# A ring of 24 weight slabs in two halves of one expert each, with working buffers carved out of it

### Which function is being tuned?

```python
def reference(x, mem, positions, ...):
    h = rmsnorm(x, g_mix)
    u = h @ w_in
    y_mla = mla_attention(...)
    y_conv = conformer_conv(...)
    x = x + concatenate([y_mla, y_conv]) @ w_out
    x = x + memory_cross_attention(rmsnorm(x, g_xattn), rmsnorm(mem, g_mem), w_xq, w_xkv, w_xo)
    x = x + moe_ffn(rmsnorm(x, g_ffn), w_router, b_router, w_up, b_up, w_down, b_down)
    return rmsnorm(x, g_final)

def moe_ffn(h, ...):
    logits = t @ w_router + b_router
    top_val, top_idx = lax.top_k(logits, 4)
    gates = jax.nn.softmax(top_val)
    # for each expert e, over the tokens that chose it:
    up = xb @ w_up[e] + b_up[e]                  # 1024 -> 2048
    glu, lin = minimum(up[:, :1024], 7), clip(up[:, 1024:], -7, 7)
    y = (glu * sigmoid(1.702 * glu) * (lin + 1)) @ w_down[e] + b_down[e]
    # out[token] += gate * y
```

### What does the change do?

The ring gets 24 slabs, in two halves of 12; expert e always takes the half e mod 2. A load for expert e waits only for expert e - 2's use of the same slabs. To make room the residual buffer and the value buffer become slabs 23 and 22, router scratch moves into them and into other buffers, the sigmoid and the activation are written over the up columns that were transposed (U_sb), the output tiles and the final gain lie in slabs 2 and 0, and the DMA descriptor scratch is set to 1 KB. Router constants are set later by GpSimd, after the cross-attention. The second half of w_xo is loaded at an earlier point (after "s13") into slabs 20 and 21. Before the last trunk job all of expert 0 and ten of the twelve slabs of expert 1 are issued. The special loading of expert 0 and expert 1 (`first_up_half`, `load_second_down`) is gone, and TensorE's waits are written for the halves.

```diff
-RING, LOADS, CYCLE = 20 // GROUP, 12 // GROUP, 5
-TURNS = (E - 2) // CYCLE - 1
+SLABS = 12
...
-        ring = sb("ring", 20 * SLAB)
+        ring = sb("ring", 2 * SLABS * SLAB)
...
-        wxo_sb = slab(4, 4).rearrange("p (k n) -> p k n", k=KT)
+        wxo_sb = slab(18, 4).rearrange("p (k n) -> p k n", k=KT)
+        buf_v = slab(22)
+        buf_x = slab(23)
-        buf_x = sb("buf_x", TT * D)
-        buf_v = sb("buf_v", TT * D)
...
-        gfin = buf_v[:, 0:D]
+        gfin = slab(0)[:, 0:D]
...
+        rt = buf_v[:, 0:256]
+        gates2 = buf_v[:, 256:256 + TT * P].rearrange("p (a s) -> p a s", a=TT)
+        before = buf_v[:, 512:512 + P]
+        sel32 = buf_v[:, 640:640 + 2 * E]
+        e_base = buf_v[:, 704:704 + 2 * E]
+        e_row = e_base[:, E:2 * E]
...
-        out_sb = buf_x[:, :].rearrange("p (a n) -> p a n", a=TT)
+        out_sb = slab(2).rearrange("p (a n) -> p a n", a=TT)
...
+        by_column = U_sb.rearrange("p (j s t) -> p j s t", j=KT, s=2)
+        sig = by_column[:, :, 0, :]
+        actT = by_column[:, :, 1, :]
         xg = buf_m[:, 0:512].rearrange("p (k s) -> p k s", k=KT)
-        sig = buf_m[:, 512:1024].rearrange("p (j t) -> p j t", j=KT)
-        actT = buf_m[:, 1024:1536].rearrange("p (j t) -> p j t", j=KT)
-        y_sb = buf_m[:, 1536:2048]
-        rt = buf_v[:, D + 808:2 * D]
+        y_sb = buf_m[:, 512:1024]
...
+        def starts(e):
+
+            return (0, 2, 4) if WIDE_FROM <= e < WIDE_TO else range(UPS + DOWNS)
+
+        def transfers_into(e, i):
+
+            return sum(1 for q in range(e % 2, e + 1, 2) if i in starts(q))
...
             wait_drained(sp, "s13")
             sp.dma_start(wout_sb, w_out[0].rearrange(kp, p=P)).then_inc(loaded["wout"], 16)
+            w_xo_v = w_xo[0].rearrange(kp, p=P)
+            sp.dma_start(wxo_sb[:, 4:8, :], w_xo_v[:, 4:8, :]).then_inc(loaded["wxo1"], 16)
             wait_drained(sp, "xk3")
...
             wait_drained(sp, "w11")
-            sp.dma_start(wxo_sb, w_xo[0].rearrange(kp, p=P)).then_inc(loaded["wxo"], 16)
+            load_up(0, 0, 2)
+            load_up(0, 0, 3)
             wait_drained(sp, "xq3")
-            load_up(1, LOADS, 2)
-            load_up(1, LOADS, 3)
+            sp.dma_start(wxo_sb[:, 0:4, :], w_xo_v[:, 0:4, :]).then_inc(loaded["wxo0"], 16)
+            load_up(1, 1, 2)
             wait_drained(sp, "xv3")
             load_up(0, 0, 0)
             load_up(0, 0, 1)
             wait_drained(sp, "xo3")
-            load_up(1, LOADS, 0)
-            load_up(1, LOADS, 1)
+            load_up(1, 1, 0)
+            load_up(1, 1, 1)
             wait_drained(sp, "wo12")
             sp.wait_ge(zeroed, 1)
             for h in range(2):
                 sp.dma_start(y_sb[h * 64:h * 64 + E, :], b_down[0, :, h * BANK:(h + 1) * BANK]).then_inc(loaded["bdown"], 16)
-            load_up(0, 0, 2)
-            load_up(0, 0, 3)
-            sp.dma_start(gfin, g_final.rearrange("(a n) -> a n", a=1).broadcast_to([P, D])).then_inc(loaded["late"], 16)
-
-            wait_drained(sp, "meta")
+            load_up(1, 1, 3)
+            load_down(1, 1, 0)
+            wait_full(sp, "gT")
+            load_down(1, 1, 1)
...
-            n1 = last_block(0)
-
-
-            def load_second_down(part, half, signal):
+            def load_slab(w, e, p, i, part, half, signal):
 
                 lo = part * WIDE + half * SLAB
-                sp.dma_start(slab(slot_of(LOADS + UPS + part) * GROUP + half), down_v[1, :, lo:lo + SLAB]).then_inc(signal, 16)
-
-            for part in range(DOWNS):
-                sp.wait_ge(first_slabs, n1 * 2 + (part + 1))
-                load_second_down(part, 0, head_in[part])
-            for part in range(DOWNS):
-                sp.wait_ge(up_steps, n1 * UPS + (part + 1))
-                load_second_down(part, 1, group_in[slot_of(LOADS + UPS + part)])
...
+            def load_expert(e, p):
 
                 n2 = last_block(e - 2)
+                for i in range(UPS):
+                    sp.wait_ge(up_steps, n2 * UPS + (i + 1))
+                    if e == E - 2 and i == UPS - 1:
+                        load_slab(up_v, e, p, i, i, 0, late_up_in)
+                        load_slab(up_v, e, p, i, i, 1, slabs_in[p][i])
+                    else:
+                        load_up(e, p, i)
                 for i in range(DOWNS):
-                    sp.wait_ge(up_steps, n2 * UPS + (DOWNS + i + 1))
-                    load_up(e, j * LOADS, i)
-                sp.wait_ge(down_steps, n2 * DOWNS + 1)
-                load_up(e, j * LOADS, DOWNS)
-                sp.wait_ge(down_steps, n2 * DOWNS + 2)
-
-            def load_wide(w, e, at, i):
-
-                slot = slot_of(at + i)
-                sp.dma_start(slab(slot * GROUP, 2 * GROUP), w[e, :, i * WIDE:(i + 2) * WIDE]).then_inc(group_in[slot], 16)
-
-            def load_expert_wide(e, j):
+                    sp.wait_ge(down_steps, n2 * DOWNS + (i + 1))
+                    load_down(e, p, i)
+
+            def load_four(w, e, p, i, part):
+
+                lo = part * 2 * WIDE
+                sp.dma_start(slab(p * SLABS + i * 4, 4), w[e, :, lo:lo + 2 * WIDE]).then_inc(slabs_in[p][2 * i], 16)
+
+            def load_expert_wide(e, p):
 
                 n2 = last_block(e - 2)
-                sp.wait_ge(up_steps, n2 * UPS + UPS)
-                load_wide(up_v, e, j * LOADS, 0)
+                for i in range(2):
+                    sp.wait_ge(up_steps, n2 * UPS + 2 * (i + 1))
+                    load_four(up_v, e, p, i, i)
                 sp.wait_ge(down_steps, n2 * DOWNS + DOWNS)
-                load_wide(up_v, e, j * LOADS, 2)
-                n1 = last_block(e - 1)
-                sp.wait_ge(up_steps, n1 * UPS + DOWNS)
-                slot = slot_of(j * LOADS + UPS)
-                sp.dma_start(slab(slot * GROUP, 2 * GROUP), down_v[e]).then_inc(group_in[slot], 16)
-
-            def load_slab(w, e, at, i, part, half, signal):
-
-                lo = part * WIDE + half * SLAB
-                sp.dma_start(slab(slot_of(at + i) * GROUP + half), w[e, :, lo:lo + SLAB]).then_inc(signal, 16)
-
-            def load_expert_whole(e, j):
-
-                load_expert(e, j)
-                if e == E - 2:
-                    at = j * LOADS
-                    load_slab(up_v, e, at, UPS - 1, UPS - 1, 0, late_up_in)
-                    load_slab(up_v, e, at, UPS - 1, UPS - 1, 1, group_in[slot_of(at + UPS - 1)])
-                else:
-                    load_up(e, j * LOADS, UPS - 1)
-                n1 = last_block(e - 1)
-                for i in range(DOWNS):
-                    sp.wait_ge(up_steps, n1 * UPS + (i + 1))
-                    load_down(e, j * LOADS, i)
-
-            for e in range(2, 2 + CYCLE):
-                if e < WIDE_FROM:
-                    load_expert_whole(e, e)
-                else:
-                    load_expert_wide(e, e)
-            with sp.Fori(1, TURNS) as turn:
-                for j in range(2, 2 + CYCLE):
-                    load_expert_wide(turn * CYCLE + j, j)
-            for j in range(2, 1 + CYCLE):
-                e = TURNS * CYCLE + j
-                if e < WIDE_TO:
-                    load_expert_wide(e, j)
-                else:
-                    load_expert_whole(e, j)
-            at = (1 + CYCLE) * LOADS
+                load_four(down_v, e, p, 2, 0)
...
+            for e in range(2, WIDE_FROM):
+                load_expert(e, e % 2)
+            with sp.Fori(WIDE_FROM // 2, WIDE_TO // 2) as turn:
+                for p in range(2):
+                    load_expert_wide(turn * 2 + p, p)
+            for e in range(WIDE_TO, E - 1):
+                load_expert(e, e % 2)
             n2, n1 = last_block(E - 3), last_block(E - 2)
 
             for i in range(DOWNS):
-                sp.wait_ge(up_steps, n2 * UPS + (DOWNS + i + 1))
-                load_up(E - 1, at, i)
+                sp.wait_ge(up_steps, n2 * UPS + (i + 1))
+                load_up(E - 1, 1, i)
+            for q in range(2):
+                for k in range(2):
+                    if q == 0:
+                        sp.wait_ge(up_steps, n2 * UPS + (DOWNS + k + 1))
+                    load_slab(up_v, E - 1, 1, DOWNS + k, DOWNS + k, q, last_up_in[q][k])
+                if q == 0:
+                    sp.wait_ge(down_steps, n2 * DOWNS + 1)
+                    load_down(E - 1, 1, 0)
+            sp.wait_ge(up_steps, n1 * UPS + 1)
+            sp.dma_start(gfin, g_final.rearrange("(a n) -> a n", a=1).broadcast_to([P, D])).then_inc(loaded["late"], 16)
             sp.wait_ge(down_steps, n2 * DOWNS + DOWNS)
-            for k in range(2):
-                load_slab(up_v, E - 1, at, DOWNS + k, DOWNS + k, 0, last_up_in[0][k])
-            sp.wait_ge(up_steps, n1 * UPS + 1)
-            load_down(E - 1, at, 0)
-            for k in range(2):
-                load_slab(up_v, E - 1, at, DOWNS + k, DOWNS + k, 1, last_up_in[1][k])
-            sp.wait_ge(up_steps, n1 * UPS + 2)
             for q in range(2):
```

(233 more changed lines are left out.)

### What did one profiled run look like?

The page is one execution under the profiler, slowest core; times in us unless marked ns, Lnnn a source line. Parts: engine busy times, 40 slices in busy tenths (PEclk is TensorE's granted clock), DMA queues, the critical chain, the costliest instruction groups (busy, mean ns, idle before and its releaser), DMA issues.

```text
span 1152.1 us, 16029 instructions
## 1 busy us (share of the span) xinstructions
PE 1130.9 (98%) x5376; PEld 502.2 (44%) x5377; DVE 358.9 (31%) x933; ACT 221.7 (19%) x429; POOL 85.2 (7%) x206
## 2 busy tenths in 40 slices
PE   9999999999999999999999999999999999999999
PEld 6785487653333333333333333333333333333333
DVE  6898413232222222222222222222222222222223
ACT  5321213121111121111111111111111111111113
POOL 2990000000000000000000000000000000000000
PEclk9999999999999999999999999999999999999999
DMA  9464336389999999999999999999999999999995
GB/s 364 188 272 176 146 146 282 156 347 429 429 435 431 427 433 433 427 432 433 396 421 437 437 422 433 437 432 423 437 437 424 431 437 433 424 426 429 424 426 244
DMA packets 28821, 437.76 MB, mean 380 GB/s; under 512 B 4017, under 2 KB 4657, under 8 KB 12017
## 3 DMA queue, kind: packets, MB, share of 16 engines
q1 hardware_dynamic: 27920, 436.10, 89.4%
q10 hardware_dynamic: 864, 1.14, 0.3%
HBM read 436.18 MB, written 1.05 MB: 379 GB/s over the span
## 4 chain that ended last, share of the span: by engine, by line
PE 77%; DMA 20%; SPq 1%; ACT 1%; issue 0%; DVE 0%; ACTq 0%; DVEq 0%
PE bank L1813 28%; DMA ring<-in_w_up_dram 20%; PE bank L1858 16%; PE total L1773 4%; PE bank L1760 4%; PE bank L1452 2%; PE bank L1471 2%; PE bank L1866 2%; PE bank L1683 2%; PE bank L1462 2%; PE bank L1767 1%; PE bank L1617 1%; PE total L1617 1%; DMA ring<-in_w_in_dram 1%; PE bank L1911 1%; PE bank L1576 1%
## 5 line engine op out<-in xcount | busy, mean ns | idle before, releaser
L1813 PE MATMUL bank<-ring,buf_m 128*64 128x512 f32 (+1 forms) x2192 | 465.2, 581 | 13.4 <-DMA ring<-in_w_up_dram 13.3
L1813 PEld LDWEIGHTS bank<-ring,buf_m 128*64 128x64 f32 x2192 | 156.9, 138 | 316.1 <-issue 286.4
L1858 PE MATMUL bank<-ring,buf_m 128*64 128x512 f32 x1056 | 239.9, 595 | 0.0
L1343 DVE COPY buf_f<-bank 128x512 f32<-128x512 f32 x32 | 22.1, 692 | 448.6 <-PE bank L1813 448.6
L1858 PEld LDWEIGHTS bank<-ring,buf_m 128*64 128x64 f32 x1056 | 72.8, 136 | 136.5 <-issue 126.5
L888 ACT ACTIVATE buf_m<-buf_f 128x256 f32<-128x256 f32 x32 | 13.3, 416 | 333.1 <-DVE buf_f L1353 333.1
L1773 PE MATMUL total<-buf_m,wr_sb 64*128 64x512 f32 x272 | 67.6, 615 | 1.6 <-ACT buf_m L897 0.8
L656 POOL TENSOR_TENSOR buf_v<-table,buf_v 128x4 f32<-128x4 f32 x33 | 6.6, 201 | 775.6 <-DVE buf_v L1331 775.3
L1760 PE MATMUL bank<-buf_k,buf_v 128*64 128x512 f32 x264 | 63.9, 605 | 0.0
L1349 DVE TENSOR_TENSOR buf_f<-bank,buf_v 128x512 f32<-128x512 f32 x64 | 44.0, 687 | 57.7 <-PE bank L1866 57.7
L897 ACT ACTIVATE buf_m<-bank,buf_v 128x512 f32<-128x512 f32 x32 | 22.0, 687 | 194.1 <-PE bank L1858 194.1
(11 more groups left out here) (389 smaller groups left out, 884.4 us busy)
## 6 DMA issues: line engine op xcount, KB each, us to landing
ring<-in_w_up_dram SPq DMA_DIRECT2D x48, 4096.0 KB, 30.0
ring<-in_w_down_dram SPq DMA_DIRECT2D x24, 4096.0 KB, 30.4
ring<-in_w_up_dram SPq DMA_DIRECT2D x29, 2048.0 KB, 15.3
ring<-in_w_down_dram SPq DMA_DIRECT2D x13, 2048.0 KB, 38.2
ring<-in_w_down_dram SPq DMA_DIRECT2D x6, 1024.0 KB, 10.8
ring<-in_w_up_dram SPq DMA_DIRECT2D x6, 1024.0 KB, 38.5
ring<-in_w_in_dram SPq DMA_DIRECT2D x4, 1024.0 KB, 17.2
ring<-in_w_xkv_dram SPq DMA_DIRECT2D x2, 2048.0 KB, 27.4
```

The source lines that it names most:

```text
L1813: ins = t_.matmul(banks[bank][h * 64:(h + 1) * 64, c0:c1], xg[:, k, :], w[:, :, k % 4, h, :], start=first, stop=last)
L1858: ins = t_.matmul(banks[2][h * 64:(h + 1) * 64, :], actT[:, f, :], group(slot_of(at))[:, lo + h * BANK:lo + (h + 1) * BANK], start=f == 0, ...
```

### What were the times without the change?

| | us |
|---|---|
| median of 3 runs | 1153.88 |
| lowest and highest | 1153.6 and 1154.08 |
| span of the profiled execution | 1152.1 |
| TensorE (PE) busy in it | 1130.9 |
| VectorE (DVE) busy | 358.9 |
| ScalarE (ACT) busy | 221.7 |
| GpSimd (POOL) busy | 85.2 |

### What was expected?

The prediction took the expert stage to be bound by the weight stream, by little. Terms of 4.9 us (early 2 MB) and 2.3 us (hole) summed to 7.2 us, from 1153.9 to 1146.7 us, range 1143 to 1150.5.

### Faster or slower?

Change in run time: +0.35%.

The changed kernel took 1157.69 us (median of 6 runs, 1157.11 to 1158.19) against 1153.96 us before (6 runs, 1153.08 to 1154.37): a ratio of 1.0035, 95% interval 1.0024 to 1.0047. It is slower, by 3.7 us, where 7.2 us less had been forecast.

What follows compares the result with a forecast made beforehand.

Steps and rivals of the forecast that it cites:

- the buffers' new places: With router constants and the strided activation: said to lie on engines that aren't on the path, and given nothing.
- The stream as the bound: Expert stage: bound by the weight stream, by little; an expert's stream 29.1 us, TensorE 26.7 us for a block.
- The early 2 MB: Trunk: half of w_xo loaded early, so 2 MB more expert weights issued before the hole at 220 us; 4.9 us less.
- The hole: Around 560 to 580 us: rate falls to 383 GB/s, ring of 20 full in an expert's second block; 2.3 us saved.
- The rival that the prediction named: Before the last experts' narrow loads: halves release slabs in a worse order, stream empties once; 1158.7 us; slower given 0.06.

### Why was the prediction wrong?

**The main cause.** The forecast was 1146.7 us, and the kernel took 1157.7. The whole difference is the load of the final gain. Its buffer became a weight slab, so its load moved from 235 us to 1090.8 us, where it stands in the queue behind the last experts' weights for 35.2 us. VectorE waits for it before the last expert's loop, though it first uses it after the last combine. VectorE was held until 1126 us, TensorE stood still for 11.2 us, and its clock was at half (0.50) when it went on. With only that wait moved to the first use of the gain, the changed kernel took 1146.15 us, 11.5 us less. With only the gain's load moved late in the kernel before, that took 1166.93 us, 13.0 us more. The second run has the old ring and the old buffers, so neither of these makes the wait.

**The step that failed.** The prediction said that the buffers' new places lie on engines that aren't on the path, and gave them nothing. The time of the instructions is indeed off the path: with the gain's wait moved, the kernel took 1146.15 us with all of the new places in it. What a new place changes as well is when the buffer may be filled, and who waits for it. The diff showed the load behind a wait on the last expert but one; the wait on the other side, in VectorE's unchanged code, is not in the diff. The trace of before gave a price: the last six weight loads of 1 MB, issued from 1087 us on, took 34.8 to 38.7 us from issue to landing. The runs put the term that was given nothing at 11.5 us.

**The stream as the bound, right.** TensorE's waits for weights fell from 13.3 to 6.2 us in the changed kernel, and with the gain's wait moved the end is set by the landing of the last down slabs. Holding 2 MB back in that kernel moved the end by 4.4 us.

**The early 2 MB, right within half a microsecond.** 4.9 us were forecast; holding as much back until after the gap in the trunk's loads cost 4.4 us. The trace bears out the reason too: from 86 to 116 us, where half of w_xo was moved to, the rate rose from 174 to 245 GB/s, which is 2.1 MB, and from 116 to 235 us it stayed at 178 and 179. Whether as much could be loaded early with w_xo left in its place wasn't tried.

**The hole, right.** 2.3 us were forecast and 2.8 us are missing in the window from 550 to 600 us before (407 against 431 GB/s). In the changed kernel it is gone, and with the down loads made to wait again for the expert ahead, it came back, as 7.3 us. What the prediction missed is that its two terms hang together. With the old condition and the early 2 MB the kernel took 1153.49 us, the same as before (ratio 0.9998): a stream that is ahead meets the full ring earlier and stands there until TensorE's second block frees slabs, at 570.29 us before and 569.50 us in that run. The early 2 MB are worth their 4.4 us only because the larger ring no longer fills up there.

**The sum.** 4.4 + 2.8 = 7.2 us, and the kernel with the gain's wait moved is 7.8 us faster than before. Some 0.6 us is left open. The stream itself ended 9 us earlier, so not all that it gained reached the end: the last step of the chain through the DMA queue is the last up slabs before (landed at 1131.7 us) and the last down slabs with the wait moved (1130.8 us). The 0.6 us aren't the slower first window of the full stream (240 to 250 us, 399 GB/s before and 430 after): with the gain's load alone moved out of it that window moved 424 GB/s, and the stream ended no earlier (216 GB/s from 1135 to 1140 us, against 215 before). The prediction's 1146.7 was the right time for a kernel without the wait, from terms of 4.9 and 2.3 us where 4.4 and 2.8 were found, so that two small misses cancel.

**The rival that the prediction named**, a stream that empties before the last experts, didn't happen: from 750 to 1050 us the rate was 430 GB/s before and after. That its 1158.7 us was near the measured time is chance. The chance of 0.06 for slower was too small for a diff that moves the buffer and the load of something the last stage waits for.

### What carries over to other kernels?

When a buffer is carved out of memory that a stream uses, list for each thing in it when it can now be loaded, how deep the queue is at that moment, and the first instruction behind the wait for it, not the first that uses it. A wait that costs nothing because its load was done 900 us ago should stand at the use before the load is moved. Where a stream sets the end, bytes that are loaded ahead of it come back in the time at the stream's own rate, here 4.4 of 4.9 us, but only if the ring never fills up later: with the old condition on the down loads, one expert that holds its slabs for two blocks took all of it back. So look for the later stop before counting on an early start.

### What did the runs show of the hardware?

A load of 0.5 MB, alone 1.2 us of stream at 431 GB/s, took 35.2 and 36.3 us from issue to landing when it was issued behind a full queue of weights, and 13.1 us in the kernel before, where less was ahead of it.

A gap of 11 us on TensorE took its granted clock from 1.00 to 0.50 (1.2 GHz), in two kernels, and the first matmuls after it ran at that level. From the first transposes after the gap to the end took 27.4 and 27.3 us, against 25.7 without a gap, so an estimated 1.6 us went to the clock. The Trainium skill, "TensorE: Matmul & The Clock Gate", Part 1, says that the default state is throttled and that activity releases it; these traces agree: in the changed kernel 0.74 from 1120 to 1125 us, in the gap, 0.50 from 1125 to 1130 us, as it ended, and 1.00 again from 1135 us.

One core read weights at 431 GB/s from 240 to 1120 us, in the changed kernel. The Trainium skill, "SBUF — State Buffer", summary, says to estimate a transfer from HBM with about 358 GB/s; the measurement here is 20% above that and decides. By its figure an expert's 12.58 MB would be an estimated 35.1 us of stream, against 29.2 us at the measured rate. "HBM Reference" in the same skill, Specifications, gives some 425 GB/s for a core that streams alone, which the 431 of this case come near.
